# Hybrid decoder step: the token scale of two norms moved behind their products, mixer tiles on four PSUM banks, and the down projection's residual summed and split in PSUM

## The diff under test

Norms 1 and 2 no longer multiply by rstd ahead of the products.

- `split_input` (ScalarE) makes `x_hi` = `xT` x w straight after a tile's residual, and the squares go to a memory of their own (`xsq`). VectorE makes `x_lo` in the same step. The sum of squares of tile m - 1 stands on TensorE behind output tile m (`add_square`), the last one inside the first product tile of the next stage.
- In the up projection VectorE multiplies the first product by rstd (`a_ready`), Silu reads that from SBUF. The second product isn't scaled: its rstd is put on the down projection's output.
- The residual of the down projection (`add_scaled`) multiplies the PSUM tile by rstd, adds `xT` into PSUM; ScalarE makes `x_hi` and the new `xT` from PSUM, VectorE `x_lo`.
- The mixer's tiles 0 to 15 go round four banks (`tile_bank`), and VectorE takes each with a product by rstd (`take`) in place of ScalarE's copy. These takes stand among VectorE's gate and decay instructions. The low-rank product is made with split operands (24 products), the gate logits stand behind tile 3. The factor 1/16 of the gate goes into the scale of the Exp instructions.
- TensorE's loop over two rounds of 11 units is written out as 22 units. GpSimd's first loads of sample states wait for the sum of squares, no longer for `xn`. The order of ScalarE's `high_part` and tile work in the down projection is mixed by when each is released.

```diff
+            def split_input(i, k):
+                w = V_NORM[i] + k
+                if i == 1:
+                    act.wait_ge(x_ready, k + 1)
+                    x = xT[:, k, :]
+                else:
+                    act.wait_ge(x_summed, k + 1)
+                    x = banks[k % 2][:, 0:T]
+                nc.scalar.activation(x_hi[:, k, :], x, ACT.Copy, scale=vecs[:, w:w + 1]).then_inc(x_hi_ready, 1)
+                if i == 2:
+                    nc.scalar.copy(xT[:, k, :], x).then_inc(x_ready, 1)
+                    act.wait_ge(x_ready, DC + k + 1)
+                nc.scalar.activation(xsq[:, k, :], xT[:, k, :], ACT.Square).then_inc(sq_ready, 1)
...
             for k in range(DC):
-                squares(1, k)
+                split_input(1, k)
...
-            for k in range(DC):
-                act.wait_ge(xn_ready, DC + k + 1)
-                nc.scalar.copy(x_hi[:, k, :], xn[:, k, :]).then_inc(x_hi_ready, 1)
...
             for n in range(FC):
-                act.wait_ge(up_done, n + 1)
...
+                act.wait_ge(a_ready, n + 1)
+                nc.scalar.activation(silF[:, n % 3, :], silF[:, n % 3, :], ACT.Silu).then_inc(sil_done, 1)
...
+            for k in range(DC):
+                while u < N + 2 and UT * (u - FC - 2) <= FC * (k + 1):
+                    high_part(u // BODY, u % BODY, split_used(u - back(u % BODY, BODY)))
+                    u += 1
+                split_input(2, k)
+            high_part(ROUNDS, 2, split_used(N + 2 - back(2, BODY)))
             std(2)
+            for u in range(2):
+                high_part(ROUNDS, u + 3, split_used(N + u))
...
+            def add_scaled(m):
+                b = banks[m % 2][:, 0:T]
+                w = V_NORM[2] + m
+                link(v.tensor_tensor(b, b, rstd[:, :], ALU.mult))
+                v.tensor_tensor(b, b, xT[:, m, :], ALU.add).then_inc(x_summed, 1)
+                dve.wait_ge(x_hi_ready, DC + m + 1)
+                dve.wait_ge(x_ready, DC + m + 1)
+                v.scalar_tensor_tensor(x_lo[:, m, :], b, vecs[:, w:w + 1], x_hi[:, m, :].bitcast(F32),
+                                       ALU.mult, ALU.subtract).then_inc(x_lo_ready, 1)
...
+                v.tensor_tensor(silF[:, n % 3, :], pairs[n % SLOTS % 3][:, 0, 0:T], rstd[:, :], ALU.mult).then_inc(a_ready, 1)
                 dve.wait_ge(sil_done, n + 1)
+                if n == 4:
+                    v.tensor_tensor(gk1_lo[:, :, :], gk1, gk1_hi[:, :, :].bitcast(F32), ALU.subtract)
...
+            def take(o):
+                dve.wait_ge(dense_done, DENSE_IN_O + o + 1)
+                b = tile_bank(o)[:, 0:T]
+                if o < 4:
+                    ins = v.scalar_tensor_tensor(qT[:, o, :], b, float(P) ** -0.5, rstd[:, :], ALU.mult, ALU.mult)
+                else:
+                    to = kT[:, o - 4, :] if o < 8 else vT[:, o - 8, :] if o < 16 else gS[:, o - 16, :]
+                    ins = v.tensor_tensor(to, b, rstd[:, :], ALU.mult)
+                ins.then_inc(q_copied, 1)
+
+            for o in range(7):
+                take(o)
             dve.wait_ge(gl_ready, 1)
...
             def project_qkvg(o):
-                bank_free(DENSE_IN_O + o)
+                if o < 2:
+                    bank_free(DENSE_IN_O + o)
+                elif o >= 4:
+                    pe.wait_ge(q_copied, o - 3 if o < 18 else o - 1)
...
             for o in range(17):
                 project_qkvg(o)
+                if o == 0:
+                    add_square(2, DC - 1)
+                    low_rank()
+                if o == 3:
+                    gate_logits()
```

More of the change, by code:

```diff
@@ L1184, in _ @@
             k4 = kT[:, :, 0:NPROMPT].rearrange("p h (n s) -> p h n s", s=CH)
+            for o in range(14, 17):
+                take(o)
             dve.wait_ge(q_copied, 8)
@@ L1192, in _ @@
             for b in range(NSAMP):
+                if 17 + b < 24:
+                    take(17 + b)
                 if b < NSUB + 3:
```

179 lines of the change are left out of this document (96 added, 83 removed).

## The program it belongs to

```python
def rmsnorm(x, w):
    y = x * lax.rsqrt(jnp.mean(x * x, axis=-1, keepdims=True) + EPS)
    return y * w
def swiglu(x, w1, w3, w2):
    return (jax.nn.silu(x @ w1) * (x @ w3)) @ w2
# layer 0, behind its mixers (pooling and S5):
h = h + jnp.concatenate([y_a, y_b], axis=-1) @ w_out
h = h + swiglu(rmsnorm(h, norm_ffn), w1, w3, w2)          # D_FF = 2816
# layer 1, gated linear attention (GLA):
xn = rmsnorm(h, norm_mix)
q, k, v, g = jnp.split(xn @ w_in, ..., axis=-1)           # 512, 512, 1024, 1024 columns
gk = jax.nn.log_sigmoid((xn @ w_gk1) @ w_gk2 + b_gk) / 16.0
...
h = h + o @ w_out
h = h + moe_ffn(rmsnorm(h, norm_ffn), ...)                # top 2 of 8 experts, then a final rmsnorm
```

## The kernel as it stood

| | us |
|---|---|
| median of 3 runs | 966.6 (966.45 to 969.71) |
| the profiled execution, its own time | 971.23 |
| its span | 969.3 |
| TensorE busy | 873.2 (90%) |
| VectorE busy | 503.9 (52%) |
| ScalarE busy | 447.1 (46%) |
| GpSimd busy | 230.9 (24%) |

### One profiled run, no edit

How to read it: one execution, slowest core, us unless ns; L and a number is a source line. 1 busy time by engine, 2 the same in 40 slices (tenths; PEclk the granted TensorE clock), 3 DMA queues, 4 the chain that set the end, 5 groups by cost and what they waited for, 6 DMA issues and landing times.

```text
span 969.3 us, 12382 instructions
## 1 busy us (share of the span) xinstructions
PE 873.2 (90%) x5075; PEld 788.4 (81%) x5075; DVE 503.9 (52%) x720; ACT 447.1 (46%) x650; POOL 230.9 (24%) x77
## 2 busy tenths in 40 slices
PE   4899994999999995998999978698999999999974
PEld 3698784999999994898998856686888888888864
DVE  6986415111110005693622162556968969869863
ACT  3915623444433234647611021324765766756742
POOL 4000031676876855384300000000000000000000
PEclk9958897999999998998965589668999999999997
DMA  9309134335535543345520004516978979869501
GB/s 351 90 1 99 7 130 179 114 119 186 190 130 188 203 151 123 138 155 194 183 100 1 1 22 180 234 57 239 313 268 308 329 274 343 293 244 371 193 0 47
DMA packets 39750, 163.55 MB, mean 169 GB/s; under 512 B 12616, under 2 KB 13912, under 8 KB 32144
## 3 DMA queue, kind: packets, MB, share of 16 engines
q1 hardware_dynamic: 30608, 151.65, 43.4%
q0 software_dynamic: 2528, 9.06, 2.8%
q10 hardware_dynamic: 6560, 2.08, 2.8%
HBM read 156.56 MB, written 6.22 MB: 168 GB/s over the span
## 4 chain that ended last, share of the span: by engine, by line
PE 62%; issue 13%; POOL 10%; DVE 8%; ACT 6%; DMA 1%; POOLq 0%; DVEq 0%; ACTq 0%
POOL w_lo L496 10%; PE pair L1808 6%; PE pair L1809 5%; PE pair L1814 5%; PE pair L1478 5%; PE pair L1448 5%; PE pair L1449 5%; PE pair L1450 5%; PE pair L1838 3%; PE pair L1842 3%; PE pair L1839 3%; PE pair L1788 2%; PE pair L1647 2%; DVE xn L907 2%; PE pair L1856 2%
## 5 line engine op out<-in xcount | busy, mean ns | idle before, releaser
L496 POOL TENSOR_TENSOR w_lo<-ring,w_hi 128x2048 fp32r<-128x2048 f32 x45 | 210.2, 4677 | 154.2 <-ACT w_hi L657 154.2
L1334 DVE TENSOR_TENSOR m_lo<-ring,m_hi 128x1792 fp32r<-128x1792 f32 (+1 forms) x120 | 193.6, 1648 | 47.3 <-ACT m_hi L814 46.6
L814 ACT CAST m_hi<-ring 128x1792 fp32r<-128x1792 f32 (+1 forms) x120 | 165.7, 1395 | 89.4 <-PE pair L1814 50.4
L1448 PE MATMUL pair<-x_hi,w_hi 128*128 128x280 f32 x544 | 161.3, 297 | 14.5 <-DVE x_lo L1125 13.4
L1449 PE MATMUL pair<-x_lo,w_hi 128*128 128x280 f32 x544 | 160.2, 294 | 0.0
L1450 PE MATMUL pair<-x_hi,w_lo 128*128 128x280 f32 x544 | 160.1, 294 | 0.0
L1448 PEld LDWEIGHTS pair<-x_hi,w_hi 128*128 128x128 f32 x544 | 104.3, 192 | 15.8 <-issue 15.0
L657 ACT CAST w_hi<-ring 128x2048 fp32r<-128x2048 f32 x45 | 85.8, 1908 | 49.5 <-PE pair L1450 49.5
L1449 PEld LDWEIGHTS pair<-x_lo,w_hi 128*128 128x128 f32 x544 | 104.2, 192 | 0.0
L1450 PEld LDWEIGHTS pair<-x_hi,w_lo 128*128 128x128 f32 x544 | 104.0, 191 | 0.0
L1808 PE MATMUL pair<-m_hi,xg_hi 128*128 128x448 f32 x256 | 95.5, 373 | 1.4 <-issue 1.4
(11 more groups left out here) (322 smaller groups left out, 1486.3 us busy)
## 6 DMA issues: line engine op xcount, KB each, us to landing
ring<-in_main SPq DMA_DIRECT2D x58, 1024.0 KB, 4.8
ring<-in_up SPq DMA_DIRECT2D x64, 896.0 KB, 6.3
ring<-in_down SPq DMA_DIRECT2D x56, 512.0 KB, 5.0
work<-in_sgla POOLq DMA_DIRECT2D x8, 512.0 KB, 5.0
out_glas<-work POOLq DMA_DIRECT2D x8, 512.0 KB, 3.1
xT<-in_xT SPq DMA_DIRECT2D x1, 1120.0 KB, 5.3
out_yT<-xn ACTq DMA_DIRECT2D x8, 132.0 KB, 1.9
work<-in_cblk SPq DMA_DIRECT2D x1, 512.0 KB, 11.5
```

The costliest lines, as they stand in the source:

```text
L496: nc.gpsimd.tensor_tensor(w_lo[i % 3][:, :, :], ring[:, i % RAW, :].rearrange("p (t m) -> p t m", m=P), w_hi[i % 3][:, :, :].bitcast(F32), ...
L814: nc.scalar.copy(m_hi[n % NHI][:, 0:size], ringf[:, at_:at_ + size]).then_inc(hi_ready, 1)
L1334: v.tensor_tensor(m_lo[:, at_:at_ + size], ringf[:, at_:at_ + size], m_hi[n % NHI][:, 0:size].bitcast(F32), ALU.subtract).then_inc(lo_read ...
L1448: mm(out, wh, hi, start=start, stop=False)
```

## Expected

TensorE's products bound the projections, with idle stretches at two norms between stages. Terms -13.9 - 2.5 + 0.5 + 2.9 - 11.8 = -24.8, taken from the median 966.6, gave 942 us, range 936 to 952.

## On the chip

The edit saved 2.6% of the run time.

| | median, us | runs | of the kernel before |
|---|---|---|---|
| before | 966.77 | 4 (966.45 to 969.71) | |
| changed | 942.05 | 4 (939.44 to 944.0) | 0.9743, 95% interval 0.9722 to 0.9764 |

The change makes the kernel 24.7 us faster. The profiled execution of the changed kernel took 939.44 us (span 937.6), the shortest of its four runs; that of before took 971.23, longer than any of the four runs in the table. So the two profiles lie 31.8 us apart, 7 us more than the medians. I therefore compare stage by stage.

The account below looks back on a forecast made before the run.

Parts of the forecast that it names:

- First norm: Handover from out to up projection: first up product starts at 148.0 instead of 161.86, -13.9 us.
- No half clock in the first unit and the eighth square: First up unit: no idle stretch, so no half clock, -2.5 us; the eighth square moves in, +0.5.
- Up projection: Up projection units: the longer path to refill a weight slot stays inside 3.6 us of cover, 0.
- Down projection: Down projection: six squares among its tiles before the last product, 0.49 us each, +2.9.
- Second norm and mixer: From last down product through mixer: 65.4 us for 77.2, with waits of 2.2 and 3.0 at tiles 14 and 15, -11.8.
- I take 0 and keep 3 for the range: Mixer, tile 15: another 0 to 3 us could be lost after waits; counted as 0.
- From there on: After the mixer: the old orders remain and the 3.05 us wait for `kblk` stays, 0.
- Prices without a row: Memset or reciprocal held by GpSimd, not seen in the trace: taken as 0; held memsets would add 7.5 us.
- 2: Mixer: VectorE held longer, by memsets or arithmetic missing its gap; 947 to 954 us, chance 0.25.
- 3: Sample stage or experts: they really wait for transfers, so at least 20 us come back; 962 to 967, chance 0.05.
- 4: Up projection: `a` held by `w_lo` although it reads PSUM, 8.7 us a unit for 6.18; 997 us, chance 0.05.
- 5: Mixer: going round four banks keeps the clock low, up to +52 us; 994 us, chance 0.02.

Follow-up runs that it names:

- e4: Changed kernel, but ScalarE first copies the first up product from PSUM to SBUF and VectorE multiplies that copy by rstd; 981.69 us, ratio 1.0167.
- e10: Changed kernel with the squares of norms 1 and 2 and the matrix of ones rounded to fp32r; 940.68 us, ratio 0.9745.
- e3: Changed kernel with the mixer's tiles on two PSUM banks in turn in place of four; 944.14 us, ratio 0.9775.
- e7: Changed kernel with VectorE's gate arithmetic in the mixer one step earlier against the takes; 943.88 us, ratio 0.972.
- e9: Order of e7, plus takes 14 to 16 and the transposes' subtractions ahead of `ke`, ScalarE's copies not behind `elast`; 936.07 us, ratio 0.9681.
- e8: Changed kernel with the sample stage reordered: TensorE's tiles one further ahead, `kblk` of sample 1 ahead of the first decays; 937.06 us, ratio 0.9702.
- e6: The changed kernel measured and profiled once more, unchanged; 945.85 us, ratio 0.9741.
- e2: First form of e5, whose gate product read a wrong buffer in the second eleven units, so it does not compute the step; 959.15 us, ratio 0.9928.
- e5: Kernel before with only the second norm and the mixer changed, first norm as before; 959.22 us, ratio 0.9915.
- e11: Changed kernel with the edits of e8, e9 and e10 in one; 931.40 us, ratio 0.9657.

## Looking back

### Why the prediction was right, step by step

**The forecast of 942 met the median of 942.05, but part of that is luck.** Within the five stages the forecast was -24.8 and the profiles show -22.3 (382.2 to 359.9); the other 2 us of the medians' difference lie outside, where I had forecast 0.

- *First norm.* Forecast: up products 13.9 us earlier; measured 14.2, twice. No half clock in the first unit and the eighth square: forecast -2.5 + 0.5 = -2.0, measured 139.9 to 138.2, -1.7 and -1.9. `x_lo` of tile 6 took 2.74 us beside a `w_lo`, as forecast up to 3, and cost nothing.
- *Up projection.* Forecast 0; units 6.18 us apart before and after. e4 shows what stood behind this 0: the same instruction from SBUF costs 36 us.
- *Down projection.* +2.9; measured +2.84, and 0.34 of each 0.49 goes when the squares are not fp32 (e10).
- *Second norm and mixer.* Forecast -11.8, measured -9.9: the step that was off. Its waits were forecast as 2.2 and 3.0 at tiles 14 and 15, caused by the exclusion of VectorE and GpSimd; measured 2.1 and 0.8 in one profile, 2.1 and 2.3 in the other, at those tiles and for that cause (e3, e7, e9). In the second profile, where the clock holds up to tile 15, these tiles start 53.7 and 59.5 us behind the last down product, forecast 53.1 and 59.1. The term that was mis-sized is the clock: "I take 0 and keep 3 for the range". In the second profile the clock fell at tile 15 for 3.4 us, which costs 1.7; in the first it fell twice earlier, once 1.7 us straight behind the gate logits, against the forecast of clock 1.00 up to tile 13, and once in tile 14, which came off the wait behind it. 1.7 for 0 is most of the 1.9 missing. (The gate logits stand as 2.0 us in the timeline and as 1.9 in the sum: 0.1.)
- *From there on.* Forecast 0, measured +0.8 in the samples. The wait for `kblk` of sample 0 stayed (2.85 for 3.05), and a second one of 1.8 is there for sample 1, which I had not listed. e8 shows that taking such waits away is worth little by itself (1.1 us for 3.7), since the last state's landing and the clock then set the end. In the chunks the profiles are 2 to 7 us shorter than before with the same work, by a clock of 0.62 in place of 0.53; a term I did not have.
- *Prices without a row.* The reciprocal (1.90 us) and the memset (0.91) are not held beside a `w_lo`. That is what the Trainium skill, page "SBUF — State Buffer", section "Who interferes with whom", says of instructions with at most one SBUF input outside the two-port modes; the trace agrees with it for these two.
- *The rivals.* 2 did not come in the changed kernel, but lay one edit away (e7). 3 is out: samples as before within 0.9, chunks not longer, and from the second out projection to the last product, the experts included, 393.7 us before and 395.5 after (393.0 and 393.2 in the second profiles). A transfer does end the sample stage (e8), but it moves with the stage. 4 is out by the 0.45 us of `a`, and its mechanism is shown real by e4 (8.13 us a unit, forecast 8.7). 5 is out: clock 1.00 from the first up product to tile 3, and two banks are slower than four (e3). The Trainium skill's page "TensorE: Matmul & The Clock Gate", section "A second HAM failure mode: psum-queue depth-cycling", tells of a kernel where going round the banks made the clock swing; here 16 tiles over four banks show no such swing beyond the short stretches that two banks show as well.

What stays open: why the clock fell for 0, 3.4 or 6.8 us behind the same wait of 1.3 us at the gate logits (below), and whether the chunks of the kernel before are slower than those of the changed one by more than chance.

### What to carry to other kernels

A factor per token can stand behind the product: the norm then leaves the path of the next stage and costs one VectorE instruction per output tile, free as long as that instruction reads PSUM and the bank's release has cover. Where an engine runs long SBUF instructions at fixed moments, put what the next stage waits for ahead of the instructions that can be held, and look again after each wait removed, since the triggers move with it. Compare kernels by the distances between first products of stages, together with the stretches at half clock in each: here that told differences of 1 to 2 us that medians of four to ten runs did not.

### What the runs showed of the hardware that I had not expected

- The same 1.3 us wait of TensorE at the gate logits was followed by no half clock at all (e3, e6), by 3.4 us of it (the first profile of the changed kernel, e4, e7, e8, e9) and by 6.8 us (e2, e5, e10, e11). Where it is 6.8, the mixer is 1.2 to 1.5 us longer than in the kernel with the same order of takes and 3.4 (e2 and e5 68.8 and e10 68.5 for 67.3, e11 63.7 for 62.5).
- The same 338 products of the chunks took from 63.3 to 70.2 us in the profiles, with a granted clock of 0.62 to 0.53.
- A square's sum between two stages cost more than its 0.49: from the last down product at 352.15 to the first mixer product at 353.02 it is 0.87 us, 0.13 of which is the product's own. It is not the price of fp32: in e10, with the square in fp32r, the first mixer product again comes 0.74 us behind the start of the square.
- In all seven profiles with the changed first norm and mixer and its four banks (both of the changed kernel, e7 to e11) the sample stage ended 5.0 to 5.5 us behind the landing of the last sample's state, which came between 43.2 and 45.2 us behind the transposes.
